# Nine split buffers in the tail, gate splits ahead of the norm of o, a shorter inverse root and other lengths of the clock fill

**Profiler page.** How to read it: one execution, slowest core, us unless ns; L and a number is a source line. 1 busy time by engine, 2 the same in 40 slices (tenths; PEclk the granted TensorE clock), 3 DMA queues, 4 the chain that set the end, 5 groups by cost and what they waited for, 6 DMA issues and landing times.

```text
span 220.4 us, 3799 instructions; the slowest of 8 cores (219.0 to 220.4 us)
## 1 busy us (share of the span) xinstructions
PE 209.2 (95%) x1428; PEld 175.8 (80%) x1428; DVE 186.1 (84%) x464; ACT 90.4 (41%) x153; POOL 1.8 (1%) x8
## 2 busy tenths in 40 slices
PE   8999998999999999999999999999999999979970
PEld 8988886888999997444549998999998888766860
DVE  0668999999995999999999999617579999989955
ACT  2557487800838413001010100224369764867440
POOL 1000000100000000000000000000000000000000
PEclk9999999999999999999999999999999999996997
DMA  5999999999999489899989999999999999960002
GB/s 131 327 294 313 323 331 339 340 326 335 328 300 274 157 221 260 274 259 311 295 241 260 266 278 280 258 280 399 303 326 344 333 333 331 320 242 12 3 0 95
DMA packets 16866, 58.63 MB, mean 266 GB/s; under 512 B 1872, under 2 KB 2256, under 8 KB 16848
## 3 DMA queue, kind: packets, MB, share of 16 engines
q1 hardware_dynamic: 16704, 58.13, 84.4%
q10 hardware_dynamic: 144, 0.26, 0.4%
HBM read 57.86 MB, written 0.52 MB: 265 GB/s over the span
## 4 chain that ended last, share of the span: by engine, by line
PE 46%; DVE 38%; DMA 7%; issue 3%; ACT 2%; SPq 2%; DVEq 0%; ACTq 0%
PE banks L1305 18%; PE banks L1277 8%; PE banks L1278 8%; PE banks L1279 8%; DMA raw<-in_w_units 7%; DVE rot L1041 5%; DVE rot L705 5%; DVE tree L705 4%; DVE ring_lo L705 2%; SPq L433 2%; PE banks L1376 2%; PE banks L1392 1%; DVE s_i L1061 1%; DVE rot L1029 1%; DVE tree L961 1%
## 5 line engine op out<-in xcount | busy, mean ns | idle before, releaser
L1305 PEld LDWEIGHTS banks<-hx,raw 128*128 128x128 f32 x576 | 65.0, 191 | 1.1 <-issue 0.9
L1305 PE MATMUL banks<-hx,raw 128*128 128x128 f32 (+1 forms) x576 | 65.7, 275 | 0.0
L705 DVE TENSOR_TENSOR ring_lo<-raw,ring_hi 128x1024 fp32r<-128x1024 f32 (+1 forms) x41 | 45.1, 1129 | 7.1 <-ACT ring_hi L486 6.6
L486 ACT ACTIVATE ring_hi<-raw 128x1024 fp32r<-128x1024 f32 (+1 forms) x41 | 38.4, 976 | 7.8 <-DMA raw<-in_x_slabs 3.8
L1317 PE MATMUL banks<-raw,hx 128*128 128x512 f32 x64 | 28.3, 597 | 0.0
L1317 PEld LDWEIGHTS banks<-raw,hx 128*128 128x128 f32 x64 | 11.9, 190 | 14.3 <-issue 14.1
L542 ACT ACTIVATE gelu_part<-gelu_part 128x128 f32<-128x128 f32 x4 | 1.2, 309 | 35.0 <-DVE gelu_part L1097 35.0
L1277 PE MATMUL banks<-wu_hi,ring_hi 128*128 128x512 f32 x32 | 12.6, 393 | 0.8 <-DVE ring_lo L705 0.8
L1278 PE MATMUL banks<-wu_lo,ring_hi 128*128 128x512 f32 x32 | 12.5, 390 | 0.0
L1279 PE MATMUL banks<-wu_hi,ring_lo 128*128 128x512 f32 x32 | 12.5, 389 | 0.0
L1041 DVE TENSOR_TENSOR_SCAN rot<-small,rot 128x128 f32<-128x128 f32 x32 | 12.4, 458 | 0.0
(11 more groups left out here) (189 smaller groups left out, 362.4 us busy)
## 6 DMA issues: line engine op xcount, KB each, us to landing
raw<-in_w_units SPq DMA_DIRECT2D x87, 512.0 KB, 9.6
rows_x<-in_x_rows SPq DMA_DIRECT2D x8, 512.0 KB, 18.4
raw<-in_x_blocks SPq DMA_DIRECT2D x4, 512.0 KB, 19.9
raw<-in_x_slabs SPq DMA_DIRECT2D x3, 512.0 KB, 12.5
hx<-in_x_ext SPq DMA_DIRECT2D x1, 520.0 KB, 21.7
b_c<-in_b_blk SPq DMA_DIRECT2D x1, 512.0 KB, 8.2
post_row<-in_post_norm SPq DMA_DIRECT2D x1, 512.0 KB, 7.8
ple_row<-in_ple_norm SPq DMA_DIRECT2D x1, 512.0 KB, 8.8
```

What stands on the lines that cost most here:

```text
L486: S.activation(hi[:, cols], raw_piece(piece), ACT.Copy).then_inc(hi_done, 1)
L705: return V.tensor_tensor(o, a, b, op)
L1305: last = M.matmul(o[:, cols], w[:, at_k:at_k + P], moving(k), start=(k == 0), stop=(k == k_count - 1))
```

**Timings so far.**

| | before |
|---|---|
| time, median of 3 runs | 221.74 us (221.73 to 221.76) |
| time of the profiled execution, and span of its slowest core | 222.19 us, 220.4 us (other cores 219.0 to 219.6) |
| busy TensorE / VectorE / ScalarE | 209.2 / 186.1 / 90.4 us |
| granted TensorE clock, profiled core, 199 to 204 us | 0.66 (0.68 on core 7, 1.00 on the six others) |
| chain that ended last, shares | TensorE 46%, VectorE 38%, DMA 7% |

**Computes.**

```python
h = rms_norm(x, pre_norm)
u_ssm, g_ssm, xc, bc, cc, g_conv, r_ssm, r_conv = split(h @ w_in)
y = gelu(s5_ssm(u_ssm, ...))
y_a = (y * sigmoid(y @ w_glu + b_glu) * silu(g_ssm)) @ w_ssm_out
y_b = (bc * causal_dwconv(cc * xc, conv_w) * silu(g_conv)) @ w_conv_out
o = (sigmoid(r_ssm) * y_a + sigmoid(r_conv) * y_b) @ w_o
x = x + rms_norm(o, post_norm)
e = (p @ w_ple) * sigmoid(x @ w_ple_gate)
x = x + rms_norm(e, ple_norm)
```

**Modification.** The ring of split buffers in the tail has nine places instead of seven; for that og, xt_hi and sig_e lie elsewhere (sig_e on e_val). The splits of the tail stand one unit earlier among the conv steps of ScalarE and VectorE. ScalarE makes the high parts of two gate tiles ahead of the squares of o instead of one between them, and VectorE their low parts ahead of the product with post_norm; the split between the low parts of the transposed residual is gone from there. The inverse root for o and e is another polynomial. The opening fill has 18 products instead of 22, the one before the transposes 4 instead of 3.

```diff
-    RAW, RING, TAIL_RING = 14, 4, 7
+    RAW, RING, TAIL_RING = 14, 4, 9
-    RMS_SCALE = 0.375
-    WARM_UP, IN_WAIT = 22, 3
+    RMS_SCALE = 0.273285
+    WARM_UP, IN_WAIT = 18, 4
...
-        RING_KB = [56, 64, 72, 80, 164, 88, 96]
+        HI_KB = [56, 64, 72, 80, 164, 88, 96, 160, 108]
+        LO_KB = [60, 68, 76, 84, 168, 92, 100, 104, 112]
...
-        og = at("og", 104, [P, D])
-        sig_e = at("sig_e", 108, [P, D])
+        og = at("og", 180.5, [P, D])
-        xt_hi = at("xt_hi", 180.5, [P, KD, NT], f32r)
+        xt_hi = at("xt_hi", 196.5, [P, KD, NT], f32r)
+        sig_e = e_val
...
@@ ScalarE @@
             conv_hi(1)
             hi_tail("co", 0, 0)
             xc_copy(2)
-            hi_tail("co", 0, 1)
+            hi_tail("co", 0, 2)
             last_tap(2)
-            hi_tail("co", 0, 2)
+            hi_tail("co", 0, 3)
             conv_hi(2)
             xc_copy(3)
-            hi_tail("co", 0, 3)
+            hi_tail("so", 0, 0)
             last_tap(3)
-            hi_tail("so", 0, 0)
+            hi_tail("so", 0, 1)
             conv_hi(3)
-            hi_tail("so", 0, 1)
+            hi_tail("co", 1, 0)
...
             last.then_inc(glu_sig, 1)
-            hi_tail("co", 1, 0)
+            hi_tail("co", 1, 1)
...
             merged_hi(1)
-            hi_tail("ple", 1, 0)
+            hi_tail("gate", 0, 1)
...
             square_o(0)
-            hi_tail("gate", 0, 0)
             square_o(1)
-            hi_tail("gate", 0, 2)
+            hi_tail("gate", 0, 3)
             for part in range(len(X_PARTS)):
                 transposed_hi(part)
...
@@ VectorE, inverse_rms_column @@
-                ts(o.bitcast(i32), a.bitcast(i32), -0.5, ALU.mult, 1597463007.0, ALU.add)
-                yield ts(c, a, -0.5 * RMS_SCALE * RMS_SCALE, ALU.mult)
-                yield stt(b, o, a, o, ALU.mult, ALU.mult)
-                yield stt(b, b, -10.0 / 3.0, b, ALU.add, ALU.mult)
-                yield stt(o, b, 5.0, o, ALU.add, ALU.mult)
-                yield stt(b, o, c, o, ALU.mult, ALU.mult)
-                yield stt(o, b, 1.5, o, ALU.add, ALU.mult)
+                yield ts(o.bitcast(i32), a.bitcast(i32), -0.5, ALU.mult, 1597463007.0, ALU.add)
+                yield stt(a, o, a, o, ALU.mult, ALU.mult)
+                stt(b, a, -4.244913303814371, a, ALU.add, ALU.mult)
+                yield stt(c, a, -0.9041567578535628, a, ALU.add, ALU.mult)
+                yield stt(o, b, 5.27246465847167, o, ALU.add, ALU.mult)
+                yield stt(o, c, 1.7088872095281746, o, ALU.add, ALU.mult)
...
@@ VectorE @@
             conv_taps(2)
+            lo_tail("co", 0, 3)
             conv_lo(2)
+            lo_tail("so", 0, 0)
             conv_product(3)
-            lo_tail("co", 0, 3)
+            lo_tail("so", 0, 1)
             conv_taps(3)
-            lo_tail("so", 0, 0)
+            lo_tail("co", 1, 0)
             conv_lo(3)
-            lo_tail("so", 0, 1)
...
-            lo_tail("co", 1, 0)
+            lo_tail("co", 1, 1)
...
             merged_lo(1)
-            lo_tail("gate", 0, 0)
+            lo_tail("gate", 0, 1)
...
-            transposed_lo(0)
-            transposed_lo(1)
-            lo_tail("gate", 0, 1)
-            transposed_lo(2)
+            for part in range(len(X_PARTS)):
+                transposed_lo(part)
             lo_tail("gate", 1, 3)
```

More of the change, by code:

```diff
@@ L138, in build_block @@
         raw = [at(f"raw{i}", 4 * i, [P, 1024]) for i in range(RAW)]
-        RING_KB = [56, 64, 72, 80, 164, 88, 96]
-        ring_hi = [at(f"ring_hi{i}", RING_KB[i], [P, 1024], f32r) for i in range(TAIL_RING)]
-        ring_lo = [at(f"ring_lo{i}", RING_KB[i] + 4, [P, 1024], f32r) for i in range(TAIL_RING)]
+        HI_KB = [56, 64, 72, 80, 164, 88, 96, 160, 108]
+        LO_KB = [60, 68, 76, 84, 168, 92, 100, 104, 112]
+        ring_hi = [at(f"ring_hi{i}", HI_KB[i], [P, 1024], f32r) for i in range(TAIL_RING)]
+        ring_lo = [at(f"ring_lo{i}", LO_KB[i], [P, 1024], f32r) for i in range(TAIL_RING)]
         wu_hi = at("wu_hi", 88, [P, KD, SSM_W], f32r)
```

**Effect.** Change in run time: +1.0%.

| | before | after |
|---|---|---|
| time, median | 221.75 us (221.73 to 221.79) | 224.11 us (223.77 to 224.28) |
| profiled execution, and span of its slowest core | 222.19 us, 220.4 us | 224.28 us, 222.5 us |
| chain that ended last: TensorE, VectorE, DMA, ScalarE | 46%, 38%, 7%, 2% | 33%, 38%, 12%, 7% |

The kernel became slower: the ratio of the times is 1.0104, with a 95% interval of 1.0084 to 1.0123.

A forecast was written before the change was run, and what follows sets the result against it. Near the end VectorE's splits were taken to feed TensorE, until 208.9 us. Gains of 0.1 and 0.2 us made -0.3 us at full clock, against +0.2 us at low clock; forecast 221.6 us, range 220.8 to 222.6.

The forecast's parts named there:

- The step that failed: Stretch from 140 to 180 us: the nine buffers themselves give nothing, since TensorE has no gap there.
- The side that was named as the strongest way to be slower: TensorE's wait at 36.69 us grows to about 1.7 us, some core's clock drops, time 223.0 us; slower had chance 0.27.
- TensorE's first product with weights: Opening: the shorter fill lets TensorE start up to 0.9 us earlier, only to wait longer for VectorE's split at 36.69.
- The terms of the tail where the clock is full: From the norm of o to the end, at full clock: the changes sum to -0.3 us.
- the product of o: VectorE's multiplication of o, at 195.20 before: begins near 195.8, 0.6 us later, behind two gate splits.
- the residual: After the norm of o: 0.4 us later, as the shorter inverse root drops a step of about 0.2 us.
- the six splits: VectorE's last gate weight splits, back to back: begin at about 201.9 instead of 202.02, a gain of 0.1 us.
- the last product: At the end: the second inverse root gives 0.2 us more, for a sum of -0.3 us at full clock.
- a loss of 0.2 us: Tail with TensorE at the low clock at 200 us: TensorE sets the end, sum +0.4 - 0.2 = +0.2 us.

**Why the prediction was wrong.**

The prediction of 221.6 us (220.8 to 222.6) missed by 2.5 us. The main cause: the change put VectorE's low parts of weight tiles two conv steps earlier, ahead of conv steps of the last pair, and ScalarE's high parts of these tiles only one. So ScalarE made them behind its own conv steps, which wait for VectorE. VectorE stood idle for 1.77 and 1.43 us, and TensorE's stretch from its first co product to its first so product grew from 5.57 to 7.46 us on the slowest core (to 7.15 or 7.16 us on five others; the slowest also lost 0.3 us to a late weight transfer that held up ScalarE). With the high parts made one more step earlier, the stretch was 5.55 to 5.57 us and the kernel took 221.65 us. With both engines' old order put back and all else changed, the kernel took 221.23 and 221.54 us; with this order alone put into the kernel before, 223.82 and 224.00 us, against 224.11 us for the whole change.

The step that failed is the one that set this stretch at nothing: "The nine buffers themselves give nothing: TensorE has no gap from 140 to 180 us". A stretch without a gap shows that nothing can be won there; that nothing can be lost there does not follow. The prediction named no term at all for the reordered splits among the conv steps, though the diff moves six high parts on ScalarE and five low parts on VectorE there. The price stood in the trace of before: in the conv pair ahead of the last one, the same order (low part directly after the product, high part after the last tap) already cost VectorE an idle 1.77 us, at 156.49 us. There TensorE had other work. The change brought it to the last pair. Before, the low part of that pair was done at 166.12 us and TensorE reached the first product that needs it at 168.95 us, a slack of 2.8 us; behind it, the low part of y was done at 169.89 us for a product at 170.31 us, a slack of 0.4 us. After, the first was done 3.6 us later (169.76 us) and the second 2.2 us later (172.09 us), both more than their slack.

The Trainium skill, page "PSUM — Partial Sum Buffer", section "Engine vs sequencer instructions", says that the queues of ScalarE and VectorE are strict first in, first out. This case's traces agree: the last tap was made at 162.23 + 0.69 = 162.92 us, but VectorE's conv step that needs it started at 165.04, behind a split that waited for its high part until 163.90.

The side that was named as the strongest way to be slower did not happen. It was a longer wait of TensorE at 36 us, behind the shorter opening fill, that would lower the clock. TensorE's first product with weights came 0.64 us earlier on the slowest core (7.56 against 8.20 us; up to 0.9 had been forecast), the wait grew from 0.78 to 1.33 us (1.7 had been forecast), and the granted clock was 1.00 on all cores from 34 to 50 us. So being slower was right as a possibility, for a wrong reason.

The terms of the tail where the clock is full (the product of o later, the splits behind it and the end earlier) were about right, and they cancel little of the loss. The kernel before and the changed kernel with both orders put back are compared on a core with a granted clock of 1.00 in the tail, core 4 of each, timeline rows. Before:

```profile
184.56 0.60 ACT L552 ACTIVATE m_hi<-banks 128x512 fp32r<-128x512 f32 x1 [3.85 <-PE banks L1367]
...
194.72 0.68 DVE L1213 SCALAR_TENSOR_TENSOR og<-banks,post_row 128x512 f32<-128x512 f32 x1
...
197.56 1.54 DVE L1219 SCALAR_TENSOR_TENSOR x<-og,rstd_o,x_own 128x256 f32<-128x256 f32 x3
...
201.54 6.89 DVE L705 TENSOR_TENSOR ring_lo<-raw,ring_hi 128x1024 fp32r<-128x1024 f32 x6
...
215.52 1.54 DVE L1258 SCALAR_TENSOR_TENSOR e_val<-e_gain,rstd_e,x 128x512 f32<-128x512 f32 x3
```

The change without its conv order:

```profile
184.89 0.60 ACT L553 ACTIVATE m_hi<-banks 128x512 fp32r<-128x512 f32 x1 [3.85 <-PE banks L1364]
...
195.56 0.68 DVE L1212 SCALAR_TENSOR_TENSOR og<-banks,post_row 128x512 f32<-128x512 f32 x1
...
198.15 1.54 DVE L1218 SCALAR_TENSOR_TENSOR x<-og,rstd_o,x_own 128x256 f32<-128x256 f32 x3
...
201.68 6.89 DVE L705 TENSOR_TENSOR ring_lo<-raw,ring_hi 128x1024 fp32r<-128x1024 f32 x6
...
215.41 1.54 DVE L1255 SCALAR_TENSOR_TENSOR e_val<-e_gain,rstd_e,x 128x512 f32<-128x512 f32 x3
```

Counted from the first row of each (0.33 us apart), the product of o comes 0.51 us later (0.6 forecast), the residual 0.26 later (0.4), the six splits 0.19 earlier (0.1), and the last product 0.44 earlier (0.3). The other cores agree. From the fill ahead of the transposes to the end of the span, cores with a granted clock of 1.00 there took 23.8 to 24.1 us before and 23.2 to 23.7 us in the two traces with the order put back, a gain of about 0.5 us. Cores with the low clock took 24.1 and 24.6 us before and 24.1 to 24.2 us in these traces; a loss of 0.2 us had been forecast for them and does not show. As a time of the whole kernel the gain is not clear of noise, with 221.23 and 221.54 us against 221.50 to 221.75 us before.

Nor is the low clock in the tail the cause. The slowest core had it before and after (granted 0.66 from 199 to 204 us before, and 0.66 from 201 to 206 us after, where all is 2 us later), and from its fill to its end it took 24.1 us before (220.4 - 196.27) and 24.3 us after (222.5 - 198.25). With the fills and the norm changed and the old conv order, none of eight cores had it in one trace and four in another, so the change of the fill is not shown to matter.

**What to carry to other kernels.**

Where two engines share a job in two halves, write both programs side by side and move both halves by the same number of steps: here two steps on both engines cost nothing, one on the first and two on the second cost about 2.3 us. Then look, for each piece, whether the first engine makes its half only behind a step that waits for the second engine, while the second engine has its half ahead of the step that this one feeds. If so, the two run one after the other where they could run side by side. An engine without a gap in a stretch has little to win there, but check its slack to each producer before the producers' order is changed: here slacks of 2.8 and 0.4 us met delays of 3.6 and 2.2 us. When several things change at once, compare the starts of each stage between two traces first; the stretch that grew points to the part of the change that did it.

**What the runs showed of the hardware that was not expected.**

In one execution the granted clock fell on some cores and not on others with the same program, after the same wait of TensorE ahead of the transposes (1.48 us before, 1.52 to 1.56 us after): on two of eight cores before, on four of eight after. On the slowest core it was 0.50, the lower of the two levels (1.2 GHz), from 200.5 to 203.5 us before and from 202.5 to 205.5 us after, and 1.00 again from 206 us at the latest. After the change the four cores with the lower clock took 24.0 to 24.3 us from the fill to the end and the four others 23.3 to 23.6 us, about 0.8 us less. Before, the two took 24.1 and 24.6 us and the six others 23.8 to 24.1 us, so it cost one of them next to nothing.

A wait of TensorE costs more than its row says. In the changed kernel, the co product with 0.77 us idle starts 169.81 - 168.66 = 1.15 us after the product before it, where products in a row start 0.23 us apart: 0.92 us are lost. The idle time is counted from the end of the earlier product's row, which lasts 0.39 us and so overlaps the next one by 0.16 us where products follow each other.
